# Depthwise convolution split between two engines, layer norm in column halves, and a later bias load, in a two-layer diffusion backbone

## What was changed

The last channel tile (7) is now shared: VectorE does taps 0 to 16 and TensorE taps 17 to 30 (`PE_TAPS = 14`), with 14 more diagonals from ScalarE, into a PSUM bank that VectorE adds at the end. The squares get four buffers. Root, reciprocal, scaling and SiLU go in two halves of the tokens, and the product with `conv_w2` waits tile by tile, for the half that it reads. The broadcast load of `mod_b` is issued behind the first three fetches of the later modulation weights.

```diff
--- before.py
+++ after.py
@@ -259,6 +259,7 @@
         lrs = view(12320, 512)
         lsq = view(12832, 1024).rearrange("p (s n) -> p s n", s=2)
         ybuf = view(13856, 4096).rearrange("p (j d) -> p j d", j=NT)
+        lsq4 = view(13856, 4 * SEQ).rearrange("p (s n) -> p s n", s=4)
         tap_diag = view(13856, TAPS * P).rearrange("p (k n) -> p k n", k=TAPS)
         cubuf = view(0, 2048).rearrange("p (s d) -> p s d", s=2)
         cjunk = view(2048, 1024)
@@ -392,6 +393,7 @@
         s_cag, s_csg, s_zin = sem("conv_glu_product"), sem("conv_gate"), sem("conv_glu")
         s_tap, s_lpe, s_lact, s_ldve = sem("conv_taps"), sem("ln_products"), sem("ln_act_steps"), sem("ln_centred_and_scaled")
         s_lnu, s_diag, s_ptap, s_pout = sem("conv_act"), sem("conv_tap_diagonals"), sem("conv_taps_pe"), sem("conv_taps_pe_out")
+        s_dfree = sem("conv_diagonals_used")
         s_cy = sem("conv_w2_product")
 
         class MoeFixed:
@@ -439,7 +441,7 @@
         s_out = sem("out_stored")
 
 
-        PE_TILE = 3
+        PE_TILE, PE_TAPS = 3, 14
         dve_tiles = [cc for cc in range(KT) if cc != PE_TILE]
 
         win = ret_w_in[0].rearrange("(p t) n -> p t n", t=KT)
@@ -600,7 +602,7 @@
             sp.wait_ge(s_cag, KT)
             for s in range(2):
                 sp.dma_start(panel[1 + 2 * s], cw2[:, :, s * W:(s + 1) * W]).then_inc(s_slot[1 + 2 * s], 16)
-            sp.wait_ge(s_lnu, KT)
+            sp.wait_ge(s_lnu, 2 * KT)
             load_router(1)
             sp.dma_start(modb[:, 2:6, :].rearrange("p r d -> p (r d)"), mod_rows[2 * D:6 * D].partition_broadcast(P)).then_inc(s_modf, 16)
             moe(1, "conv")
@@ -612,7 +614,6 @@
 
         @block.gpsimd
         def _(pool):
-            pool.dma_start(modb[:, 2:6, :].rearrange("p r d -> p (r d)"), mod_b[0, 2 * D:6 * D].partition_broadcast(P)).then_inc(s_mbias, 16)
             pool.wait_ge(s_wv, 16)
             pool.wait_ge(s_nu, n_mix[0].tile + NT)
 
@@ -630,6 +631,7 @@
 
             for quarter in range(3):
                 fetch(quarter)
+            pool.dma_start(modb[:, 2:6, :].rearrange("p r d -> p (r d)"), mod_b[0, 2 * D:6 * D].partition_broadcast(P)).then_inc(s_mbias, 16)
             for k in range(HEADS * NMOD):
                 for q in range(4):
                     quarter = 4 * k + q
@@ -860,21 +862,28 @@
                 if 2 <= cc < 5:
                     for k in range((cc - 2) * 11, min((cc - 1) * 11, TAPS)):
                         act.activation(tap_diag[:, k, :], ident, ACT.Copy, scale=chp[:, PE_TILE, k:k + 1]).then_inc(s_diag, 1)
+            act.wait_ge(s_dfree, 1)
+            for k in range(PE_TAPS):
+                act.activation(tap_diag[:, k, :], ident, ACT.Copy, scale=chp[:, KT - 1, TAPS - PE_TAPS + k:TAPS - PE_TAPS + k + 1]).then_inc(s_diag, 1)
             act.wait_ge(s_ptap, 1)
             act.activation(cacc[:, PE_TILE, :], ps[:, 6, :], ACT.Identity, bias=chp[:, PE_TILE, TAPS:TAPS + 1]).then_inc(s_pout, 1)
             act.wait_ge(s_lpe, 1)
             act.activation(mu, ps[:, 4, :], ACT.Copy, scale=1.0 / D).then_inc(s_lact, 1)
             for cc in range(KT):
                 act.wait_ge(s_ldve, cc + 1)
-                if cc >= 2:
-                    act.wait_ge(s_lpe, cc)
-                act.activation(lsq[:, cc % 2, :], cacc[:, cc, :], ACT.Square).then_inc(s_lact, 1)
+                if cc >= 4:
+                    act.wait_ge(s_lpe, cc - 2)
+                act.activation(lsq4[:, cc % 4, :], cacc[:, cc, :], ACT.Square).then_inc(s_lact, 1)
             act.wait_ge(s_lpe, 1 + KT)
-            act.activation(lrs, ps[:, 5, :], ACT.Sqrt, bias=eps_ln, scale=1.0 / D).then_inc(s_lact, 1)
-            for cc in range(KT):
-                act.wait_ge(s_ldve, KT + cc + 1)
-                act.activation(zin[:, cc, 0:SEQ], cacc[:, cc, :], ACT.Silu, bias=chp[:, cc, 33:34], scale=chp[:, cc, 32:33])\
-                    .then_inc(s_lnu, 1)
+            for part in range(2):
+                half = slice(part * SEQ // 2, (part + 1) * SEQ // 2)
+                act.activation(lrs[:, half], ps[:, 5, half], ACT.Sqrt, bias=eps_ln, scale=1.0 / D).then_inc(s_lact, 1)
+            for part in range(2):
+                half = slice(part * SEQ // 2, (part + 1) * SEQ // 2)
+                for cc in range(KT):
+                    act.wait_ge(s_ldve, (part + 1) * KT + cc + 1)
+                    act.activation(zin[:, cc, half], cacc[:, cc, half], ACT.Silu, bias=chp[:, cc, 33:34], scale=chp[:, cc, 32:33])\
+                        .then_inc(s_lnu, 1)
             between(SLOW, "conv", n_moe[1], lambda j: ybuf[:, j, :], lambda j: act.wait_ge(s_y, NT + j + 1),
                     sgate.rearrange("p s n -> p (s n)"), sgate.rearrange("p s n -> p (s n)"))
             moe(1, "conv")
@@ -1239,8 +1248,16 @@
                         pe.wait_ge(s_zin, PE_TILE + 1)
                         pe.wait_ge(s_diag, k + 1)
                         last = pe.matmul(ps[:, 6, :], tap_diag[:, k, :], zin[:, PE_TILE, k:k + SEQ], start=(k == 0), stop=(k == TAPS - 1))
+                    if cc == KT - 2:
+                        last.then_inc(s_dfree, 1)
                     if cc == KT - 1:
                         last.then_inc(s_ptap, 1)
+            pe.wait_ge(s_zin, KT)
+            for k in range(PE_TAPS):
+                pe.wait_ge(s_diag, TAPS + k + 1)
+                last = pe.matmul(ps[:, 7, :], tap_diag[:, k, :], zin[:, KT - 1, TAPS - PE_TAPS + k:TAPS - PE_TAPS + k + SEQ],
+                                 start=(k == 0), stop=(k == PE_TAPS - 1))
+            last.then_inc(s_ptap, 1)
             pe.wait_ge(s_ccol, 1)
             for n, cc in enumerate(dve_tiles[:-1] + [PE_TILE, KT - 1]):
                 if cc == PE_TILE:
@@ -1251,8 +1268,7 @@
             last.then_inc(s_lpe, 1)
             for cc in range(KT):
                 pe.wait_ge(s_lact, 1 + cc + 1)
-                pe.matmul(ps[:, 5, :], ones, lsq[:, cc % 2, :], start=(cc == 0), stop=(cc == KT - 1)).then_inc(s_lpe, 1)
-            pe.wait_ge(s_lnu, KT)
+                pe.matmul(ps[:, 5, :], ones, lsq4[:, cc % 4, :], start=(cc == 0), stop=(cc == KT - 1)).then_inc(s_lpe, 1)
             for s in range(2):
                 pe.wait_ge(s_slot[1 + 2 * s], 48)
             for j in range(NT):
@@ -1260,6 +1276,7 @@
                     turn(n_moe[1], j - 2, cmubuf)
                 for half in range(2):
                     for cc in range(KT):
+                        pe.wait_ge(s_lnu, j // 2 * KT + cc + 1)
                         last = pe.matmul(ps[:, 2 * j + half, :], zin[:, cc, j * P:(j + 1) * P], panel[1 + 2 * half][:, cc, :],
                                          start=(cc == 0), stop=(cc == KT - 1))
                 last.then_inc(s_cy, 1)
@@ -1720,22 +1737,30 @@
             glu(0, 0)
             for cc in dve_tiles:
                 dve.wait_ge(s_zin, cc + 1)
-                taps(cc, range(21))
+                taps(cc, range(21 if cc < KT - 1 else TAPS - PE_TAPS))
                 for ahead in range(cc + 1, min(cc + 3 if cc + 1 == PE_TILE else cc + 2, KT)):
                     glu(ahead, ahead % 2)
-                taps(cc, range(21, TAPS))
+                if cc < KT - 1:
+                    taps(cc, range(21, TAPS))
+                    dve.wait_ge(s_dve, st.n)
+                    dve.tensor_tensor(tile(cacc, cc), tile(cacc, cc), lrs, ADD).then_inc(s_tap, 1)
+                    continue
                 dve.wait_ge(s_dve, st.n)
-                dve.tensor_tensor(tile(cacc, cc), tile(cacc, cc), lrs, ADD).then_inc(s_tap, 1)
+                st.then(dve.tensor_tensor(tile(cacc, cc), tile(cacc, cc), lrs, ADD))
+                dve.wait_ge(s_ptap, 2)
+                dve.tensor_tensor(tile(cacc, cc), tile(cacc, cc), ps[:, 7, :], ADD).then_inc(s_tap, 1)
             dve.wait_ge(s_tap, KT - 1)
             dve.wait_ge(s_lact, 1)
             for cc in range(KT):
                 dve.tensor_tensor(cacc[:, cc, :], cacc[:, cc, :], mu, SUB).then_inc(s_ldve, 1)
-            dve.wait_ge(s_lact, 2 + KT)
-            st.then(dve.reciprocal(lrs, lrs))
-            for cc in range(KT):
+            for part in range(2):
+                half = slice(part * SEQ // 2, (part + 1) * SEQ // 2)
+                dve.wait_ge(s_lact, 2 + KT + part)
+                st.then(dve.reciprocal(lrs[:, half], lrs[:, half]))
+                dve.wait_ge(s_dve, st.n)
                 dve.wait_ge(s_ldve, KT)
-                dve.wait_ge(s_lact, 1 + cc + 1)
-                dve.tensor_tensor(cacc[:, cc, :], cacc[:, cc, :], lrs, MUL).then_inc(s_ldve, 1)
+                for cc in range(KT):
+                    dve.tensor_tensor(cacc[:, cc, half], cacc[:, cc, half], lrs[:, half], MUL).then_inc(s_ldve, 1)
             dve.wait_ge(s_crow, 16 * 7)
             dve.wait_ge(s_modf, 32)
```

## What the kernel has to compute

```python
mod = (silu_c @ mod_w[i] + mod_b[i])[:, None, :]
sh_m, sc_m, g_m, sh_f, sc_f, g_f = jnp.split(mod, 6, -1)
u = modulate(rms_norm(h, norms[i, 0]), sh_m, sc_m)
...
def conv_module(hh, w1, b1, w_dw, b_dw, ln_g, ln_b, w2, b2):
    z = hh @ w1 + b1
    a, gate = jnp.split(z, 2, -1)
    u = a * jax.nn.sigmoid(gate)
    u = lax.conv_general_dilated(u, w_dw[:, None, :].astype(u.dtype), window_strides=(1,),
                                 padding=[(CONV_WIDTH // 2, CONV_WIDTH // 2)],
                                 dimension_numbers=('NWC', 'WIO', 'NWC'),
                                 feature_group_count=D_MODEL) + b_dw
    uf = u.astype(jnp.float32)
    mu = jnp.mean(uf, -1, keepdims=True)
    var = jnp.mean(jnp.square(uf - mu), -1, keepdims=True)
    uf = (uf - mu) * lax.rsqrt(var + LN_EPS) * ln_g.astype(jnp.float32) + ln_b.astype(jnp.float32)
    u = jax.nn.silu(uf.astype(u.dtype))
    return u @ w2 + b2
```

## The kernel as it stood

| what | value |
|---|---|
| time, median of 3 runs | 2658.81 us (2655.9 to 2664.59) |
| the profiled execution: time, and its span | 2660.31 us, 2658.3 us |
| mean granted TensorE clock | 0.959 |
| PE, DVE, ACT, POOL busy | 91%, 31%, 13%, 19% |
| 1620 to 1680 us: PE, DVE busy | 54.65, 59.93 of 60 us |
| 1680 to 1726 us: PE, DVE, ACT busy; granted clock | 30.82, 45.93, 1.37 of 46 us; 0.88 |
| 1726 to 1800 us: PE, DVE, ACT busy; granted clock | 59.83, 29.82, 24.02 of 74 us; 0.87 |
| first 110 us: DMA | 31.66 MB, with about 390 GB/s in most of the slices up to 63 us |

### One profiled run, no edit

The page is one execution under the profiler, slowest core; times in us unless marked ns, Lnnn a source line. Parts: engine busy times, 40 slices in busy tenths (PEclk is TensorE's granted clock), DMA queues, the critical chain, the costliest instruction groups (busy, mean ns, idle before and its releaser), DMA issues.

```text
span 2658.3 us, 25323 instructions
## 1 busy us (share of the span) xinstructions
PE 2428.2 (91%) x8407; PEld 1188.7 (45%) x8407; DVE 816.9 (31%) x1483; ACT 349.4 (13%) x559; POOL 507.4 (19%) x663
## 2 busy tenths in 40 slices
PE   6999999999989999899999979788899898999997
PEld 3444444444454444444444434335544444444443
DVE  3427171623261111111111169935311111111112
ACT  3010110101110111111111121031111111111011
POOL 0101010100012232322232200000233232233221
PEclk8999999999979999999999989887999999999999
DMA  9424343332037999999999530112499999999984
GB/s 351 157 96 143 111 142 111 117 136 77 39 160 286 359 344 340 365 343 353 336 360 337 195 133 0 63 52 100 182 354 351 356 348 348 347 351 345 332 296 144
DMA packets 164588, 622.12 MB, mean 234 GB/s; under 512 B 31136, under 2 KB 39424, under 8 KB 128830
## 3 DMA queue, kind: packets, MB, share of 16 engines
q1 hardware_dynamic: 112750, 510.09, 49.1%
q0 software_dynamic: 51792, 111.42, 15.1%
HBM read 617.08 MB, written 65.33 MB: 257 GB/s over the span
## 4 chain that ended last, share of the span: by engine, by line
DMA 41%; PE 37%; DVE 12%; issue 4%; ACT 2%; POOLq 1%; POOL 1%; SPq 0%; DVEq 0%; ACTq 0%
DMA sum_rows<-arena 37%; PE ps L1126 6%; DVE arena L1713 5%; PE ps L988 5%; PE ps L998 4%; PE ps L1031 4%; PE ps L1018 3%; PE ps L1152 3%; PE ps L1263 2%; PE ps L1011 2%; PE ps L958 1%; DMA ring<-in_moe_w 1%; DMA arena<-u_rows,arena 1%; DMA h<-in_mod_w 1%; PE ps L1207 1%
## 5 line engine op out<-in xcount | busy, mean ns | idle before, releaser
L1126 PE MATMUL ps<-ring,arena 128*128 128x512 f32 x1200 | 580.9, 631 | 96.1 <-DMA ring<-in_moe_w 93.4
L1126 PEld LDWEIGHTS ps<-ring,arena 128*128 128x128 f32 x1200 | 228.5, 200 | 391.5 <-issue 387.4
L691 POOL DMA_INDIRECT sum_rows<-arena x134 | 215.2, 1606 | 870.9 <-DMA sum_rows<-arena 573.0
L1152 PE MATMUL ps<-ring,arena 128*128 128x512 f32 x600 | 270.7, 594 | 4.1 <-DVE arena L1663 4.1
L1668 DVE COPY arena<-ps 128x512 f32<-128x512 f32 x59 | 40.8, 692 | 634.7 <-PE ps L1119 634.7
L1141 PE MATMUL ps<-ring,arena 128*64 128x256 f32 x1888 | 216.8, 382 | 0.0
L828 ACT ACTIVATE arena<-ps,arena 128x1024 f32<-128x1024 f32 (+1 forms) x134 | 124.0, 926 | 472.1 <-PE ps L1152 302.5
L1141 PEld LDWEIGHTS ps<-ring,arena 128*64 128x64 f32 x1888 | 131.2, 137 | 103.6 <-issue 44.8
L680 POOL DMA_INDIRECT arena<-u_rows,arena x140 | 148.7, 1062 | 129.2 <-POOL arena L673 109.9
L1119 PE MATMUL ps<-cst,arena 128*128 128x128 f32 (+1 forms) x1088 | 153.2, 278 | 13.9 <-DMA arena<-u_rows,arena 12.2
L1119 PEld LDWEIGHTS ps<-cst,arena 128*128 128x128 f32 (+1 forms) x1088 | 136.1, 194 | 64.7 <-issue 33.2
(11 more groups left out here) (279 smaller groups left out, 2128.8 us busy)
## 6 DMA issues: line engine op xcount, KB each, us to landing
ring<-in_moe_w SPq DMA_DIRECT2D x402, 1024.0 KB, 12.3
h<-in_mod_w POOLq DMA_DIRECT2D x80, 512.0 KB, 5.1
ring<-in_ret_w_in SPq DMA_DIRECT2D x8, 2048.0 KB, 11.5
ring<-in_conv_w SPq DMA_DIRECT2D x6, 2048.0 KB, 13.2
ring<-in_mod_w SPq DMA_DIRECT2D x4, 2048.0 KB, 20.9
ring<-in_ret_w_in SPq DMA_DIRECT2D x8, 1024.0 KB, 10.0
ring<-in_ret_w_out SPq DMA_DIRECT2D x4, 2048.0 KB, 7.5
ring<-in_shared_w SPq DMA_DIRECT2D x6, 1024.0 KB, 7.0
```

The source lines that it names most:

```text
L691: pool.indirect_dma_start(dst, bass.IndirectOffsetOnAxis(ap=idx_col[:, 2 + s:3 + s], axis=0), yb[:, s, 0:W] if halves else yb[:, s, :], No ...
L1126: last = pe.matmul(ps[:, 4 * s, :].rearrange("p (w n) -> p w n", w=2), xT[:, s, t, :], w[:, t], start=(t == 0), stop=(t == KT - 1))
L1152: last = pe.matmul(ps[:, (5, 2)[s] + half, :], ex_hT[:, s, f, :], w2[:, f, half * W:(half + 1) * W], start=(f == 0), stop=(f == FT - 1))
```

## On the chip

Faster: a run takes 0.62% less time than it did.

The kernel after takes 2645.47 us (median of 5 runs, 2640.89 to 2646.43) against 2659.01 us before on the same chip: a ratio of 0.9938, 95% interval 0.9927 to 0.9949, or 14 to 19 us less. Its profiled execution took 2646.01 us with a span of 2643.9 us, 14.4 us less than the 2658.3 us of before; the mean granted clock is 0.966.

A forecast was written before the change was run, and what follows sets the result against it. VectorE paced the convolution's end before; TensorE was to become the limit there. Gains of 16 (tail) + 1 (clock) + 2 (start) = 19 us gave 2640 us, range 2632 to 2649.

The forecast's parts named there:

- Moving 14 taps makes TensorE the limit and brings 5.5 us: End of the convolution: VectorE's part ends near 1719 us, TensorE's last column sum near 1724 against 1729.3, about 5.5 us gained.
- The sums of squares take 7 us: Layer norm after the convolution: with four buffers and a TensorE hardly idle, 7 us instead of 9.44.
- The product with `conv_w2` starts near 1735.5 us: End of the convolution: shorter sums, root wait and halved stages let this product begin near 1735.5 us instead of 1751.68.
- the term of 16 us: End of the convolution: the whole gain forecast up to the start of the product with conv_w2, 16 us.
- Perhaps 1 more from a clock that stays up: End of the convolution: perhaps 1 us gained beyond the 16 us, from a clock that stays up.
- 2 us from the start, because the later bias holds VectorE: Kernel start: first retention product some 5 us earlier, but VectorE waits for the bias until near 63.5 us; 2 us remain.
- The strongest way to a slower kernel: Bias lands much later than 63.5 us, VectorE's delay passes through head 0 and eats the tail's gain: 2668 us; slower 0.02.

## Afterwards

### Why the prediction was right, and where it missed

**The main cause.** The kernel is faster because the serial chain at the end of the convolution got shorter: the product with `conv_w2` starts 15.0 us earlier (1736.66 instead of 1751.68 us), and the profiled span fell by 14.4 us. Two parts make it, and they add. With only the last tile shared between the engines, the stretch from tile 3's last taps to that product fell from 54.8 to 47.4 us; with only the layer norm in halves and four buffers to 47.0 us; with both to 39.6 us. Of these 15.1 us, 5.6 come from a last column sum that ends earlier (26.8 instead of 32.4 us into the stretch), 2.3 from the sums of squares (7.13 instead of 9.44 us), and 7.2 from TensorE's wait between them and the product (3.59 instead of 10.77 us), which the halves shorten. With both but the bias load left at the start the kernel took 2642.66 us, ratio 0.9936, against 0.9938 for the whole change, so the later load of the modulation bias adds nothing measurable to it; the intervals of these ratios (0.9919 to 0.9954 and 0.9927 to 0.9949) leave room for a few us.

**Moving 14 taps makes TensorE the limit and brings 5.5 us: right.** The prediction priced a tap at 0.67 us on VectorE and 0.88 on TensorE and let the last column sum end near 1724 us; it ended at 1723.8, with tile 7 complete on VectorE at 1718.4. With 11 instead of 14 taps on TensorE the mean was ready 1.7 us earlier in the stretch, which shows that TensorE was the limit at 14; with 11 TensorE waited 0.63 us for VectorE, so the two are balanced in between. The Trainium skill, "VectorE: DVE Perf Modes", in the section on the TRN2 errata, gives 691 ns for an fp32 addition of 512 columns; the trace agrees for the two additions that close the tile (0.69 us each).

**The sums of squares take 7 us: right (7.13), for a mixed reason.** With two buffers and a busy TensorE they took 7.70 us, with four buffers behind an idle one 8.66 us, before 9.44. So the busy TensorE was worth 1.7 us of the 2.3 and the extra buffers, on top of it, 0.6. That a TensorE with little idle time brings 7 us is not certain: with 11 taps and four buffers the sums took 8.83 us, at a granted clock that fell to 0.50 just after they began.

**The product with `conv_w2` starts near 1735.5 us: 1.2 us too early a forecast.** The root began at 1733.1, as the forecast terms ahead of it give. From there the root of the first half and the half reciprocal (1.75 us) brought VectorE to its first scaling at 1735.45, SiLU began at 1735.92 and the first product at 1736.66. The halving worked as forecast; the term of 16 us measured 15.0.

**"Perhaps 1 more from a clock that stays up": this step failed.** The clock did stay at 1.00 through the sums of squares, but that was already in the 7 us. TensorE then stood 3.6 us, and towards the end of that gap, at 1735.5 us, the clock fell to 0.50. The product that follows kept it for its first 5.6 us (before, for 3.8 us), so its first two token tiles took 30.50 us, before 29.61: 0.9 us lost where 1 was to be won. With 11 taps they took 27.70 us, at 1.00 throughout. The Trainium skill, "TensorE: Matmul & The Clock Gate", Part 1, describes two states, 1.2 and 2.4 GHz, and calls the lower one the default that activity lifts. The trace agrees in both: before, TensorE idles from 1710.8 us and the slice from 1717 to 1721 reads 0.50, the product starts at 0.50 at 1751.68 us and reads 1.00 from 1755.5 us on. The fall does not come at once, as the slice from 1741 to 1745, with TensorE idle just behind the sums, still reads 1.00.

**2 us from the start, because the later bias holds VectorE: right at the products with v; as a term of the sum it does not show.** The first product came 5.2 us earlier, the bias landed at about 65 us (forecast 63.5) and held VectorE for 13.0 us, and the products with v came 2.1 us earlier. The forecast spread the hold over the first token tile (1 us) and the third (2 us). It came whole ahead of the first, where TensorE waited 1.7 us for VectorE's modulation sum (2.7 us in the kernel with nothing but this load moved); the next such sum brought no wait. The strongest way to a slower kernel, a bias that lands much later, did not occur. But only 1.8 us were left at head 1 (188.09 against 189.90), 1.0 us within head 1, where TensorE waited 1.74 us for a modulation sum instead of 0.89, and 1.0 us at 1513 us, behind the first mixture of experts. At the last taps of the convolution nothing was left (-0.1 us). The wait within head 1 is not tied to the bias: it was 0.89 to 2.15 us in the four profiles with the bias at the start and 0.70 to 1.74 in the three with it later. Between the experts and the last taps the first product with `conv_w1` took 16.61 us instead of 15.87; over the seven profiles it took 15.44 to 16.61 us. So one pair of profiles cannot say what of a gain of 2 us reaches the end, and that stays open: the kernels with the bias at the start reached the end of the first mixture of experts at 1513.97 to 1518.22 us, those with the later bias at 1510.67 to 1512.95, and the last taps at 1696.93 to 1700.54 against 1692.96 to 1697.02. The move alone took 2655.31 us against 2658.45, interval 0 to 5.8 us less. With the shortened tail it showed nothing (2645.47 us with it, 2642.66 without). The load was not made cheaper, only reordered: in the first 64 us both kernels move 23.32 MB. The Trainium skill, "DMA: Bandwidth & Descriptors", in the section "Issuing engines are not separate DMA queues", says that transfers issued by GpSimd and SyncE run on the same 16 DMA engines; the trace agrees, as both kernels move 366 to 394 GB/s in every 8 us from 16 to 56 us, and 5.2 us at such a rate are about the 2 MB of the bias.

**The sum.** Forecast 16 + 1 + 2 = 19 us; the two profiles show 15.0 - 0.9 = 14.1 for the tail (14.2 from tile 3's last taps to the third token tile, 85.08 to 70.87), -0.1 from all that lies ahead of it and 0.3 behind it, 14.4 in all. The medians differ by 13.5 us. The likeliest time, 2640 us, was 5.5 us too low, inside its range of 2632 to 2649. In the two profiles 1.0 us of the shortfall is the product's later start, 1.9 the clock in the product and 2.1 what was forecast for the start.

### What to carry to other kernels

Work moved from the engine that ends last should be priced on both engines until they end together: here 0.67 us a tap on one and 0.88 on the other, and the remaining sums on the receiver count too; with 14 taps the receiver was the limit, with 11 the giver. In a serial chain of several engines, cutting a tile into halves takes the second half of every element-wise stage out of the wait (10.77 to 3.59 us here), and gains on separate pieces add: 7.4 and 7.7 us alone, 15.1 together. A few us won at the start of a long kernel are no term of the sum until the stages between it and the end are shown to pass them on, and a shorter idle gap of TensorE is not the same as a clock that stays up: read the granted clock of the product behind each gap.

### What the hardware showed that was not expected

Whether an idle gap of TensorE costs the clock was not to be told from its length. With 11 taps on TensorE it stood 2.1 us ahead of the sums of squares (and 0.6 us ahead of the last column sum), and the clock fell just after they began (0.63 in that slice), which cost 1.7 us against the kernel after. With 14 taps, in the kernel after and with the shared tile alone, it stood the same 2.1 us at the same place, and the clock stayed at 1.00. Later in the kernel with 11 taps a gap of 3.6 us, ahead of the product with `conv_w2`, left the clock at 1.00, while in the kernel after a gap of the same 3.6 us at the same place ended at 0.50. So the 2.8 us that 11 taps gain from tile 3's last taps to the third token tile of that product (68.09 against 70.87 us) are 1.7 us from the earlier sums, -1.7 us from the clock in the sums of squares and 2.8 us from the clock in the product. What decides where the clock falls these runs do not show.
